# Six staging buffers for stored value tiles, and a new order of the first instructions

**Profiler page.** One profiled execution on the slowest core, in us unless ns is written; L12 is line 12 of the kernel. 1 busy time (PEld: TensorE's weight loads), 2 busy tenths in 40 slices (PEclk: granted clock), 3 DMA queues, 4 the chain that ended last, 5 costly groups with the idle time before them and its releaser, 6 DMA issues.

```text
span 1515.9 us, 28477 instructions; the slowest of 8 cores (1511.9 to 1515.9 us)
## 1 busy us (share of the span) xinstructions
PE 1477.8 (97%) x11360; PEld 848.1 (56%) x11360; DVE 927.4 (61%) x1477; ACT 697.8 (46%) x1169; POOL 141.5 (9%) x286
## 2 busy tenths in 40 slices
PE   4999999999999999999999999999999999999997
PEld 2454445577666666666766665766444444444443
DVE  4677777335775848667459575686854444445445
ACT  4445454344565656645356557565322222232222
POOL 4121113000010000100000000001100000000001
PEclk9999999999999999999999999999999999999999
DMA  9965554413150431502424205144943233343233
GB/s 250 153 127 102 117 103 81 72 39 83 32 104 15 100 54 38 82 14 45 106 38 94 40 17 112 27 95 67 188 103 108 83 105 91 84 111 105 62 112 125
DMA packets 67764, 132.07 MB, mean 87 GB/s; under 512 B 8752, under 2 KB 34480, under 8 KB 67376
## 3 DMA queue, kind: packets, MB, share of 16 engines
q1 hardware_dynamic: 49296, 96.70, 24.0%
q0 software_dynamic: 18336, 33.56, 16.5%
HBM read 130.17 MB, written 33.62 MB: 108 GB/s over the span
## 4 chain that ended last, share of the span: by engine, by line
PE 90%; DMA 6%; DVE 3%; issue 1%; ACT 0%; SPq 0%; POOL 0%; DVEq 0%; POOLq 0%; ACTq 0%
PE ps L405 52%; PE ps L699 10%; PE ps L1089 7%; PE ps L1119 6%; PE ps L855 6%; PE ps L719 3%; PE ps L808 3%; DMA X<-xw 2%; DMA gc_s<-X 2%; DMA X<-gc_s 2%; PE ps L450 1%; DVE X L905 1%; DMA v_s<-X 1%; DVE X L830 0%; DVE X L442 0%
## 5 line engine op out<-in xcount | busy, mean ns | idle before, releaser
L405 PE MATMUL ps<-hnT,wbf 128*128 128x512 bf16 (+1 forms) x3008 | 665.5, 373 | 2.6 <-DVE hnT L398 1.6
L405 PEld LDWEIGHTS ps<-hnT,wbf 128*128 128x128 bf16 x3008 | 282.1, 98 | 312.5 <-DVE X L894 2.6
L395 ACT ACTIVATE X<-ps 128x512 bf16<-128x512 f32 (+2 forms) x320 | 219.1, 693 | 201.7 <-PE ps L405 157.7
L820 ACT ACTIVATE X<-ps 128x512 bf16<-128x512 f32 x384 | 204.1, 614 | 116.9 <-PE ps L808 116.9
L405 PE MATMUL ps<-hnT,X 128*128 128x512 bf16 (+1 forms) x1152 | 245.5, 367 | 0.0
L870 DVE TENSOR_TENSOR X<-ps,X 128x512 f32<-128x512 f32 x128 | 110.9, 866 | 157.9 <-PE ps L855 118.5
L405 PEld LDWEIGHTS ps<-hnT,X 128*128 128x128 bf16 x1152 | 108.0, 98 | 125.2
L1094 DVE SCALAR_TENSOR_TENSOR hnT<-hnT,ps 128x512 f32<-128x512 f32 x128 | 87.1, 685 | 146.1 <-PE ps L1089 146.1
L830 DVE TENSOR_TENSOR X<-X,et 128x512 bf16<-128x512 bf16 x384 | 145.9, 419 | 37.3 <-ACT X L820 36.3
L699 PE MATMUL ps<-wbf,hnT 128*128 128x128 bf16 x2720 | 164.6, 220 | 0.0
L699 PEld LDWEIGHTS ps<-wbf,hnT 128*128 128x128 bf16 x2720 | 159.2, 114 | 3.3
(11 more groups left out here) (60 smaller groups left out, 982.4 us busy)
## 6 DMA issues: line engine op xcount, KB each, us to landing
X<-xw SPq DMA_DIRECT2D x80, 512.0 KB, 6.3
wbf<-w_in POOLq DMA_DIRECT2D x95, 256.0 KB, 6.0
y<-X SPq DMA_DIRECT2D x31, 512.0 KB, 3.9
X<-w_in POOLq DMA_DIRECT2D x17, 256.0 KB, 18.9
ga_s<-X SPq DMA_DIRECT2D x32, 128.0 KB, 4.2
X<-ga_s SPq DMA_DIRECT2D x8, 512.0 KB, 8.4
X<-gc_s SPq DMA_DIRECT2D x8, 512.0 KB, 9.1
gc_s<-X SPq DMA_DIRECT2D x24, 128.0 KB, 6.5
```

Source lines behind the costliest of these rows:

```text
L395: return op("act", lambda e: e.activation(out=out, in_=in_, func=AF.Copy), reads=reads, writes=writes)
L405: fns.append(lambda e, kt=kt: e.matmul(bv.cols(c0, n), lhsT=wf(kt), rhs=hnT.cols(kt * WT + t0, n), start=(kt == 0), stop=(kt == 7)))
L820: op("act", lambda e, bv=bank(sb_ + hh), hh=hh: e.activation(out=prv.cols(hh * 512, 512), in_=bv.cols(0, 512), func=AF.Exp, scale=0.125), ...
```

**Starting point.**

- time, median of 3 runs: 1518.55 us (1517.28 to 1518.56)
- the profiled execution's own time: 1517.51 us
- its span, slowest core (7): 1515.9 us
- spans of cores 0 to 7: 1515.3, 1513.5, 1514.0, 1511.9, 1514.2, 1512.5, 1515.8, 1515.9 us
- PE busy: 1477.8 us, 97% of the span
- DVE, ACT, POOL busy: 927.4, 697.8, 141.5 us
- PE share of the chain that ended last: 90%
- `vpair` matmuls (L719), first and last start: 319.6 and 747.1 us, in two stretches
- share of the 16 DMA engines in use, 0 to 36 us: 0.95
- PE busy in 316 to 352 us, 714 to 750 us: 36.00 and 33.89 us of 36

**Computes.**

```python
hn = _rmsnorm(x, norm_g)
proj = jnp.einsum('bsd,de->bse', hn, w_in)                   # 1024 -> 9216
q, k, v, z_a, hc, gb, gc, z_b, g = jnp.split(proj, _split_points(), axis=-1)
for gi in range(3):                                          # dilation 1, 4, 16
    o, l = _dilated_band_attention(q[:, :, gi], k[:, :, gi], v[:, :, gi], dil, radius, slopes[gi])
attn = ...                                                   # weighted by the softmax denominators
a = jnp.einsum('bsc,cd->bsd', jax.nn.silu(z_a) * attn, w_attn_out)
u = gc * hc                                                  # conv over 3 neighbours
c = jnp.einsum('bsc,cd->bsd', jax.nn.silu(z_b) * (gb * conv), w_conv_out)
merged = g_a * a + g_c * c                                   # sigmoid gates
y = _rmsnorm(x + jnp.einsum('bsd,de->bse', merged, w_o), final_g)
```

**Patch.** There are six staging buffers and semaphores instead of two. They lie at bytes 19968 to 24576 of the big buffer X, the 12 tiles of value buffer 0 that a unit of dilation 4 leaves unused. The constant part of each staging buffer is written once per buffer and pattern, so six times instead of twice. At the beginning, the square of tile 3 moves ahead of the copy of tile 0; the copy of tile 3 moves ahead of the square and the scaling of tile 4; and three small DVE operations that need the loaded constants move from ahead of all scaling to behind that of tile 4.

```diff
-                         + ["d_e0", ..., "d_g31", "d_vs20", "d_vs21"]
+                         + ["d_e0", ..., "d_g31", ] + ["d_vs2%d" % i for i in range(6)]
...
-        vst_ = [xb(81920 + 768 * i, 768, BF16) for i in range(2)]
-        vst32 = [xr(81920 + 768 * i, 768, F32) for i in range(2)]
+        vst_ = [xb(19968 + 768 * i, 768, BF16) for i in range(6)]
+        vst32 = [xr(19968 + 768 * i, 768, F32) for i in range(6)]
...
             dma("sp", "d_c2", cf.cols(CF_CW, 32), cfp_d.ap(), writes=[R_const])
+
+        def const_ops():
             op("dve", lambda e: e.tensor_scalar(out=cf.cols(CF_HB, 16), in0=cf.cols(CF_BG, 16), scalar1=0.5,
                                                 scalar2=None, op0=ALU.mult), reads=[R_const], writes=[R_const])
             for k in range(2):
...
-        pipe([(SS, 2), (NS, 1), (TS, 1), (ES, 0)])
+        pipe([(SS, 2), (NS, 1), (TS, 1), (SS, 3), (ES, 0)])
         conv_wload(0, (), (2,))
-        pipe([(SS, 3), (NS, 2), (TS, 2), (ES, 1)])
+        pipe([(NS, 2), (TS, 2), (ES, 1)])
         conv_wload(0, (), (3,))
-        pipe([(SS, 4), (NS, 3), (TS, 3), (ES, 2), (NS, 4), (ES, 3)])
+        pipe([(NS, 3), (ES, 2), (TS, 3), (ES, 3), (SS, 4), (NS, 4)])
+        const_ops()
...
-                    k = vsc["i"] % 2
+                    k = vsc["i"] % 6
...
-                        vsc["left"] = 2
+                        vsc["left"] = 6
```

More of the change, by code:

```diff
@@ L228, in build_program @@
         dma_sem_names = (["d_w%d" % i for i in range(NWS)] + ["d_cw%d" % i for i in range(8)]
-                         + ["d_e0", "d_e1", "d_c", "d_c2", "d_gb", "d_fg", "d_wao", "d_wco", "d_g31", "d_vs20", "d_vs21"]
+                         + ["d_e0", "d_e1", "d_c", "d_c2", "d_gb", "d_fg", "d_wao", "d_wco", "d_g31", ] + ["d_vs2%d" % i for i in range(6)]
                          + ["d_xa%d" % i for i in range(6)] + ["d_x3%d" % i for i in range(6)] + ["d_y%d" % i for i in range(6)]
```

**Outcome.** The edit hardly moved the run time (-0.28%).

| | before | after |
|---|---|---|
| median of 12 runs | 1517.43 us | 1513.35 us |
| ratio, 95% interval | | 0.9972 (0.9962 to 0.9982) |
| spans of cores 0 to 7, profiled execution | as above | 1509.1, 1509.9, 1510.5, 1508.9, 1510.4, 1511.3, 1510.2, 1508.7 us |
| mean of the eight spans | 1514.1 us | 1509.9 us |
| second stretch of paired values, first to last matmul start, cores 0 to 7 | 34.2, 34.8, 33.7, 33.7, 34.2, 34.2, 33.8, 34.9 us | 30.9 or 31.0 us on every core |

Some executions of either kernel were disturbed, on one die or both; the median of the undisturbed ones is 1517.28 us before and 1513.07 us after, and the ratio is taken from these. The kernel is faster by 0.28%, 4.2 us. The direction and the place were forecast, 3.1 us was the forecast size, and 1513.07 us lies a little under the lower end of the range, 1513.2 us.

What follows compares the result with a forecast made beforehand. The prediction took PE to set the time, so idle time or slow matmuls removed count. 2.1 to 3.7 us from the second stretch plus 0.3 us at the beginning, near 3.1 us, gave 1515.4 us, range 1513.2 to 1517.4 us.

Steps and rivals of the forecast that it cites:

- the hole: Second stretch of value pairs: DVE waits 4.05 us for stores, PE then 2.11 us; expected wholly gone on every core.
- the sum: Whole kernel: 2.1 to 3.7 us from the second stretch plus 0.3 us at the beginning, near 3.1 us gained.
- the price of the hole: Second stretch of value pairs: 2.1 us for certain on the slowest cores, 3.7 us where slow matmuls came with it.
- The mechanism: Second stretch: both staging buffers wait for their stores, stopping DVE, then PE; six buffers give each store some 10 us.
- the start: Beginning: first projection about 1 us earlier, but little reaches the end; counted as 0.3 us.
- The premise: Beginning: ACT waits for the load of tile 8 until 28.46 us, so little of the 1 us gain lasts.
- the engines are full: Beginning: DMA engines are 95% in use, so the load of tile 8 lands only slightly earlier; 0.3 us counted.
- The way to the other side: Beginning: longer PE wait, slow matmuls and a delayed tile 8 load cost over 3 us net, 1522 us; slower: chance 0.06.
- The named danger: Ahead of 31.15 us: PE's wait grows by 1 us to some 2.5 us, and slow matmuls follow.

**Why the prediction was right about the hole and short on the sum.**

**The main cause, shown.** The kernel is 0.28% (4.2 us) faster because PE no longer stops in the second stretch in which the values of two head pairs are projected together. With six staging buffers and the old order at the beginning, the ratio was 0.9973 (0.9962 to 0.9983); with the new order and two buffers, 1.0002 (0.9992 to 1.0013). On all eight cores the stretch shrank from 33.7 to 34.9 us to 31.0 us, 3.2 us in the mean.

**Why the hole was there.** I argued that two buffers wait for their stores, and didn't ask why the stores were late only here. POOL issues six weight loads within 3.2 us, at 711 us, after standing still for 59 us behind one occupied slot, and the stores share the DMA engines with them. One store, the first, took 7.9 to 8.7 us to land, where the median in the quiet first stretch was 1.7 us; the next was issued only when it had landed, because the program makes each store wait for the one before it. With these loads held back to 732 us and two buffers, the hole at 722 us disappeared and came back behind them, with waits of 4.4 and 5.9 us on core 0's DVE. The Trainium skill, page "DMA: Bandwidth & Descriptors", section "Queues, rings and completion order", says that each DMA engine takes turns, packet by packet, between the queues that have work for it. The trace shows no such turns at first: on core 7, from the store's issue at 715.3 us to 720 us, packets of the loads ran and none of the store; from 720 to 724 us packets of both ran, 286 and 144. What holds the store back in those first 5 us no row here shows.

**The step that failed: the price of the hole.** The mechanism was right, and this term of the sum was too small. The forecast took 2.1 us for certain on the slowest cores and 3.7 us where slow matmuls came with it, and with 0.3 us for the start it came to 3.1 us. The six buffers alone, without the new order, brought 4.1 us (2.6 to 5.8 us by the interval, which still holds 2.8 us, the middle of the forecast). Two things were left out.

First, what the hole cost one core. It was 2.9 us on core 6 and 4.0 us on core 7, 3.2 us in the mean. PE's listed waits were only 2.0 to 2.6 us. Slow matmuls add 1.7 us each on cores 1 and 7. The rest is some 0.2 us at each stop: a listed wait begins at the end of the last matmul's record, which is 0.27 us long, while matmuls that run through start 0.11 us apart, and the next matmul after a stop is slower to follow by 0.05 us. Core 6, which I read as 2.1 us, had the stretch 2.9 us longer than after the change. The length of the stretch on each core, from first to last start of its matmuls, would have given the whole sum; one line of waits did not.

Second, the time is that of the slowest core, which need not be the same in each execution. Before, the slowest span lay 2.5 us above the mean of the eight, over 22 executions; with the six buffers alone, 1.7 us, over eight. So 3.2 us came off the mean and another 0.8 us off the slowest core's excess. That the slow matmuls behind the hole, which hit two cores of eight in the profiled execution, make this excess is plausible, but not shown: with three buffers, where no core had them there, it was 2.5 us as well.

**Six buffers, and not three.** The prediction said that six buffers give a store some 10 us, which takes in a stall of 4 us. The outcome was right, the picture was not: the delay doesn't end with the stall. Since stores go out one at a time, every later one is late too, 7 to 15 us behind its pair's matmuls in the changed kernel, with up to five earlier stores not yet landed when a further pair's matmuls were done. Six buffers were enough with little to spare, and that was in part luck. With three buffers PE still waited 1.0 us in the mean, the stretch took 32.4 us, and the ratio was 0.9989 (0.9979 to 0.9999); on core 0 DVE then waited eight times for stores, 11.3 us in all, and half of that after the weight loads had landed. Four and five buffers were not run.

**The start, a second miss.** I put down 0.3 us, since ACT waits for the load of tile 8, the last of the hand-ordered tiles, before it squares it, and the DMA engines are 95% busy. The start became 1.1 us shorter: the square of tile 8 begins at 27.43 us in the mean instead of 28.50 us. The premise, that this load is what counts, was right. The step from "the engines are full" to "it can't land sooner" was wrong, because the order within full queues had changed. The square of tile 3 now stands ahead of the third weight load in POOL's program, so that this load is issued at 17.7 us, behind that of tile 8, and not at 15.8 us ahead of it. With the weight load alone put back to 16 us, the square of tile 8 started at 28.42 us; with the constants moved late and tile 3 in the old order, at 28.44 us. I had read the diff as changes on ACT and DVE and left out what waits behind them on POOL.

**What of the start reaches the end.** 1.1 us at 27 us was 0.8 us at the first paired value near 319 us, as means of eight cores. With the six buffers in place the mean of the eight spans was 1509.9 us with the new order (1509.4 to 1510.2 us in nine executions) and 1510.8 us without (1510.3 to 1511.1 us in eight), on different occasions; with two buffers, the new order brought 0.6 us in that mean, and nothing measurable on the slowest core. So some 0.6 to 0.9 us seems to last to the end on the average core. On the time it isn't resolved: six buffers give 0.9972 with the new order and 0.9973 without.

**The number itself.** The forecast started from 1518.55 us, the median of three runs; more runs of the same kernel give 1517.28 us. That is 1.3 us, and the change of 4.2 us instead of 3.1 us is another 1.1 us; together they put 1513.07 us just below the range. From the base that the forecast used, the same change would have ended at 1514.3 us, inside it.

**The way to the other side.** The named danger was a longer PE wait around 30 us with slow matmuls behind it. It didn't occur in the changed kernel's profiled execution, where no core waited more than 1.4 us there. It is real, though: with the third weight load early and the rest as changed, one core waited 2.97 us and its next eight projection matmuls took 3.62 us instead of 1.89 us.

**What to carry to other kernels.**

When a buffer waits for a store, look at what else was issued to the DMA engines in those microseconds, and move that burst to see whether it is the cause. Look also at what each store waits for before it is issued: if every store waits for the one before it, one late store makes all that follow late, and the buffers have to carry this lag, not the longest single wait. Whether the stores need that order at all is worth asking first; here it wasn't tried. Full DMA engines don't fix when a given load lands: moving a compute instruction in a queue that also issues loads moves those loads, and the order decides which lands first. For what a hole costs, compare the length of the whole stretch on each core with a twin that has no hole (here the first stretch, 30.9 us), and not only the listed waits.

**What the runs showed of the hardware.**

**The clock after a wait isn't a function of its length.** In the kernel before, the windows view of core 7 around the hole:

```profile
724.00:728.00 4.00, 3.63 (x19) 2.88 (x20) 1.40 (x4) 0.00 (x0) 0.00 (x0) 0.58 0.31 75
728.00:733.00 5.00, 5.00 (x50) 4.99 (x48) 3.72 (x8) 1.16 (x1) 0.00 (x0) 0.99 0.19 61
```

The granted clock (behind the engines' numbers) was 0.58 in the mean of these 4 us, and 0.50, the lower level of 1.2 GHz, between 725 and 727 us, after a PE wait of 2.11 us. Core 1 lost the clock too, after 2.03 us. Cores 0 and 4 waited 2.25 and 2.18 us in the same place and kept full clock. With the new order and two buffers, a wait of 1.62 us near 67 us was followed by slow matmuls. In the hole the loss cost 1.7 us: the next 30 matmuls took 4.8 us on cores 1 and 7 and 3.1 us on core 0. The whole hole cost six cores 2.7 to 3.2 us and these two 3.9 and 4.0 us.

**A store beside a burst of loads can start late, not only run slowly.** In the kernel before, the first packet of the store issued near 715 us started 4.7 to 5.3 us behind its issue on the eight cores, while 328 to 373 packets of the weight loads started; in the quiet first stretch, near 335 us, it was 0.8 us. The store moves 96 KB and takes 1.6 to 1.7 us when it is alone.

**A short POOL instruction can take as long as the DVE instruction beside it.** In the changed kernel, core 5:

```profile
23.74 1.28 DVE L444 SCALAR_TENSOR_TENSOR X<-X,stat 128x1024 bf16<-128x1024 f32 x1
23.79 1.28 POOL L421 TENSOR_SCALAR stat<-stat 128x1 f32<-128x1 f32 x1
```

This POOL instruction takes 0.19 us elsewhere. The Trainium skill, page "SBUF — State Buffer", section "SBUF: two separate sides", says that a DVE instruction with two SBUF inputs and a GpSimd instruction that reads SBUF shut each other out for the whole instruction; the trace agrees, POOL's end at 25.07 us lies just behind DVE's at 25.02 us. In the chain of waits of this kernel three such POOL rows of 1.2 to 1.3 us stand ahead of the transposes near 30 us.
